# Neighbourhood attention: values stationary in two column halves, softmax weights divided before they are transposed

## What was changed

- The value product of a query tile is turned round: the 64 value columns of a head are the stationary operand and the 128 transposed queries move. Two heads write the two halves of the partitions of one PSUM bank, by two column halves of the array, in turn. The product comes out transposed already, so the closing transposes and the tile `n_o` go. It is made for two heads at once, in even steps, ahead of the transposes.
- The division moves from the output to the exponentials: a reciprocal and a multiply in place for each unit, on VectorE, between the exponential and the transposes.
- The split of the last quarter of two weight chunks is made one step sooner, on VectorE the splits come at the end of a step, and the copies out of the dense products behind the division in all steps but one.

```diff
--- before.py
+++ after.py
@@ -215,8 +215,8 @@
 
 
 
-NA_SPLITS = [((0, 1, 2, 3), ("s", 0)), ((4, 5, 6, 6), ("qk", 1)), ((8, 9, 10, 11), ("qk", 3)),
-             ((14, 15, 16, 17), ("v", 5)), ((19, 20, 21, 22), ("nqk", 1)), ((23, 24, 25, 26), ("nqk", 3))]
+NA_SPLITS = [((0, 1, 2, 2), ("s", 0)), ((4, 5, 6, 6), ("qk", 1)), ((8, 9, 10, 11), ("qk", 3)),
+             ((14, 15, 16, 17), ("v", 5)), ((19, 20, 21, 21), ("nqk", 1)), ((23, 24, 25, 26), ("nqk", 3))]
 
 
 def na_pieces(u, more):
@@ -242,24 +242,22 @@
         dense = None
     before = NA_DENSE.get(u - 1)
     ready = before[0] if before and before[1][-1] == 1 and (more or before[0][0][0] != "n") else None
-    return part(u), part(u - 2), part(u - 3), part(u - 4), dense, ready
+    return part(u), part(u - 2), part(u - 4) if u % 2 == 0 else None, part(u - 4), dense, ready
 
 
 def na_keys(more):
     keys = []
     for u in range(NA_STEPS):
-        score, trans, out, close, dense, _ = na_step(u, more)
+        score, trans, out, _, dense, _ = na_step(u, more)
         if score:
             keys.append(("s", u))
+        if out and out[1] == 0:
+            keys.append(("o", out[0]))
         if trans:
             keys.append(("pt", u - 2))
-        if out and out[1] == 0:
-            keys.append(("o", out[0]))
-        if close and close[1] == QUAD - 1:
-            keys.append(("tr", close[0]))
         if dense and dense[1][0] == 0:
             keys.append(dense[0])
-    place = {"s": [0, 1], "pt": [2, 3], "o": [4, 5], "tr": [4, 5]}
+    place = {"s": [0, 1], "pt": [2, 3], "o": [4, 5]}
     seen = {}
     out = []
     for k in keys:
@@ -351,7 +349,6 @@
         n_b = put("n_b", [P, 2, 3 * P], 93)
         n_p = put("n_p", [P, 2, 3 * P], 168)
         n_pt = put("n_pt", [P, 2, 3 * P], 171)
-        n_o = put("n_o", [P, 2, 256], 174)
         n_w = [put(f"n_w{f}", [P, 2, 2048], kb, F32R) for f, kb in enumerate((48, 176))]
         ident = sb("ident", [P, P])
         ident16 = sb("ident16", [P, P], BF16)
@@ -524,6 +521,7 @@
         ple_gated = [sem(f"ple_gated{l}") for l in range(2)]
         na_high, na_mask = sem("na_high"), sem("na_mask")
         na_bias, na_exp = [sem(f"na_bias{g}") for g in range(2)], sem("na_exp")
+        na_weights, na_upper = sem("na_weights"), sem("na_upper")
 
         def fill(pe, phase, key, i=0):
 
@@ -1302,7 +1300,7 @@
 
             def attended(t):
 
-                drained(act, "nal", ("tr", t))
+                drained(act, "nal", ("o", t))
                 nc.scalar.copy(xt[0][:, :, t * P:(t + 1) * P], n_ot[:, :, t * P:(t + 1) * P]).then_inc(na_th, 1)
 
             def attention(phase, q, i):
@@ -1331,7 +1329,8 @@
                         high_of_chunk(act, ph, c, i, pieces=[k])
                     if close and close[1] == QUAD - 1:
                         t = close[0]
-                        b, done = filled(act, phase, ("tr", t), i)
+                        act.wait_ge(na_upper, at(t + 1, TT, q))
+                        b, done = filled(act, phase, ("o", t), i)
                         nc.scalar.copy(n_ot[:, bass.ds(q * 2, 2), t * P:(t + 1) * P],
                                        b[:, 0:2 * P].rearrange("p (f n) -> p f n", f=2)).then_inc(done, 1)
                     if phase == "nal" and u in NA_ATTENDED:
@@ -1708,7 +1707,7 @@
 
             def attention(phase, q, i):
                 for u in range(NA_STEPS):
-                    score, trans, out, close, product_now, _ = na_step(u, phase == "na")
+                    score, trans, out, _, product_now, _ = na_step(u, phase == "na")
                     if u == 0:
                         prompt_ready(pe, ("nqk", 3), q)
                     if u == 3:
@@ -1728,30 +1727,31 @@
                                                         start=(qk == kk == 0), stop=(kk == 1))
                                 if kk == 1:
                                     last.then_inc(full, 1)
-                    if trans:
-                        v = u - 2
-                        pe.wait_ge(na_exp, at(v + 1, len(units), q))
-                        transposes(phase, ("pt", v),
-                                   [n_p[:, v % 2, k * P:(k + 1) * P] for k in range(NA_KEYS[trans[0]][1])], i)
                     if out:
-                        v = u - 3
+                        v = u - 4
                         t, h = out
                         k0, nk, _ = NA_KEYS[t]
                         if h == 0:
                             o_bank, o_full = fill(pe, phase, ("o", t), i)
                             if t >= 2:
                                 drained(pe, phase, ("v", k0 + nk - 1), i)
-                        drained(pe, phase, ("pt", v), i)
-                        for k in range(nk):
-                            last = nc.tensor.matmul(o_bank[:, h * NA_DH:(h + 1) * NA_DH], n_pt[:, v % 2, k * P:(k + 1) * P],
-                                                    n_v[:, k0 + k, h * NA_DH:(h + 1) * NA_DH],
-                                                    start=(k == 0), stop=(k == nk - 1))
-                        if h == QUAD - 1:
-                            last.then_inc(o_full, 1)
-                    if close and close[1] == QUAD - 1:
-                        t = close[0]
-                        drained(pe, phase, ("o", t), i)
-                        transposes(phase, ("tr", t), [n_o[:, t % 2, k * P:(k + 1) * P] for k in range(2)], i)
+                        for k in range(2):
+                            drained(pe, phase, ("pt", v + k), i)
+                        last = [None, None]
+                        for j in range(nk):
+                            for k in range(2):
+                                last[k] = nc.tensor.matmul(o_bank[k * NA_DH:(k + 1) * NA_DH, h // 2 * P:(h // 2 + 1) * P],
+                                                           n_v[:, k0 + j, (h + k) * NA_DH:(h + k + 1) * NA_DH],
+                                                           n_pt[:, (v + k) % 2, j * P:(j + 1) * P],
+                                                           start=(j == 0), stop=(j == nk - 1))
+                        if h == QUAD - 2:
+                            last[0].then_inc(na_upper, 1)
+                            last[1].then_inc(o_full, 1)
+                    if trans:
+                        v = u - 2
+                        pe.wait_ge(na_weights, at(v + 1, len(units), q))
+                        transposes(phase, ("pt", v),
+                                   [n_p[:, v % 2, k * P:(k + 1) * P] for k in range(NA_KEYS[trans[0]][1])], i)
                     if product_now and u != 2 * QUAD:
                         dense(*product_now, phase, chunk_of(product_now[0], phase, q, i), i)
 
@@ -2223,21 +2223,11 @@
 
             def attention(phase, q, i):
                 for u in range(NA_STEPS):
-                    score, trans, _, close, _, ready = na_step(u, phase == "na")
+                    score, trans, _, _, _, ready = na_step(u, phase == "na")
                     if phase == "nal" and u - 1 in NA_ATTENDED:
                         attended(NA_ATTENDED[u - 1])
-                    if ready:
+                    if ready and u == 2 * QUAD:
                         product_out(phase, ready, i)
-                    if close and close[1] == QUAD - 1:
-                        t = close[0]
-                        b, done = filled(dve, phase, ("o", t), i)
-                        chain.link(v.reciprocal(rden[:], den[:, t % 2, :]))
-                        v.tensor_tensor(n_o[:, t % 2, :].rearrange("p (h d) -> p h d", h=QUAD),
-                                        b[:, 0:256].rearrange("p (h d) -> p h d", h=QUAD),
-                                        rden[:].rearrange("p (h a) -> p h a", a=1).broadcast_to([P, QUAD, NA_DH]),
-                                        ALU.mult).then_inc(done, 1)
-                    for ph, c, k, _ in na_pieces(u - 1, phase == "na"):
-                        low_of_chunk(dve, ph, c, i, pieces=[k])
                     if score:
                         t, h = score
                         g = int(t >= 2)
@@ -2254,13 +2244,25 @@
                                                accum_out=nmx[:, u % 2:u % 2 + 1]).then_inc(done, 1)
                         if u + 1 < len(units):
                             masked(u + 1, q)
+                    if 1 <= u <= len(units):
+                        t, h = units[u - 1]
+                        w = NA_KEYS[t][1] * P
+                        dve.wait_ge(na_exp, at(u, len(units), q))
+                        hold(dve)
+                        chain.link(v.reciprocal(rden[:, h:h + 1], den[:, t % 2, h:h + 1]))
+                        v.tensor_scalar(n_p[:, (u - 1) % 2, 0:w], n_p[:, (u - 1) % 2, 0:w], rden[:, h:h + 1], None, ALU.mult)\
+                            .then_inc(na_weights, 1)
+                    if ready and u != 2 * QUAD:
+                        product_out(phase, ready, i)
                     if trans and u % 2 == 1:
```

(4 more changed lines are left out.)

## The program it belongs to

```python
s = jnp.einsum('bhnid,bhanjd->bhniaj', q_r, k_rows).astype(F32) + bias
p = jax.nn.softmax(s.reshape(B, NA_HEADS, n_cb, NA_Q_COLS, kr * NA_BAND_COLS), axis=-1)
p = p.reshape(s.shape).astype(v.dtype)
o = jnp.einsum('bhniaj,bhanjd->bhnid', p, v_rows)
```

## Baseline

| | before |
|---|---|
| median of 3 runs | 2486.73 us (2486.14 to 2489.03) |
| the profiled execution | 2483.04 us |
| its span in the trace | 2481.3 us |
| TensorE matmul busy | 2391.4 us (96%) |
| VectorE busy | 1717.5 us (69%) |
| ScalarE busy | 1342.2 us (54%) |
| mean granted TensorE clock | 0.986 |

### Profiler output for the unedited kernel

The page is one execution under the profiler, slowest core; times in us unless marked ns, Lnnn a source line. Parts: engine busy times, 40 slices in busy tenths (PEclk is TensorE's granted clock), DMA queues, the critical chain, the costliest instruction groups (busy, mean ns, idle before and its releaser), DMA issues.

```text
span 2481.3 us, 33679 instructions
## 1 busy us (share of the span) xinstructions
PE 2391.4 (96%) x11982; PEld 1967.2 (79%) x11982; DVE 1717.5 (69%) x1845; ACT 1342.2 (54%) x1454; POOL 296.3 (12%) x360
## 2 busy tenths in 40 slices
PE   8999999999979999999999999998879999999997
PEld 6878788677768888888878888887668888888876
DVE  6455455345779888888866556555478888888864
ACT  4223223122457777777764444444247777777762
POOL 1000000000111111111111101000111111111011
PEclk9999999999989999999999999998989999999999
DMA  6424324222499999999970523232399999999941
GB/s 236 127 71 137 112 89 141 68 92 86 170 360 399 389 389 390 396 391 394 359 184 22 138 84 93 90 89 77 120 343 394 395 390 390 389 396 394 345 135 43
DMA packets 210962, 577.28 MB, mean 233 GB/s; under 512 B 24385, under 2 KB 65857, under 8 KB 210753
## 3 DMA queue, kind: packets, MB, share of 16 engines
q1 hardware_dynamic: 193584, 526.35, 56.7%
q0 software_dynamic: 17296, 49.83, 7.9%
HBM read 547.80 MB, written 30.43 MB: 233 GB/s over the span
## 4 chain that ended last, share of the span: by engine, by line
PE 91%; DVE 3%; DMA 3%; ACT 1%; issue 1%; POOL 0%; SPq 0%; DVEq 0%; POOLq 0%; ACTq 0%
PE bank L1558 42%; PE bank L1444 37%; PE bank L1373 5%; PE bank L1381 4%; PE bank L1746 2%; PE bank L1726 1%; DMA rows_normed<-xn_late 1%; DVE d_parts L615 1%; DMA m_x<-rows_normed,idx_t 0%; DMA resid<-in_x_sample 0%; DMA rows_summed<-m_y,idx_out 0%; DMA raw<-in_ret_w_in 0%; DVE top_i L1946 0%; DVE m_at L1948 0%; DMA resid<-rows_summed 0%
## 5 line engine op out<-in xcount | busy, mean ns | idle before, releaser
L2080 DVE TENSOR_TENSOR w_parts<-wt,w_parts 128x2048 fp32r<-128x2048 f32 x384 | 874.5, 2289 | 134.7 <-ACT w_parts L1135 125.8
L1135 ACT CAST w_parts<-wt 128x2048 fp32r<-128x2048 f32 x384 | 734.3, 1913 | 195.9 <-PE bank L1558 185.4
L1558 PE MATMUL bank<-w_parts,m_xt 128*128 128x512 f32 x2976 | 689.3, 390 | 2.1 <-ACT m_y L1193 2.1
L1558 PEld LDWEIGHTS bank<-w_parts,m_xt 128*128 128x128 f32 x2976 | 556.1, 188 | 117.5 <-issue 2.9
L1444 PE MATMUL bank<-d_parts,xt 128*128 128x512 f32 (+1 forms) x1872 | 388.7, 364 | 5.0 <-DVE d_parts L615 5.0
L1558 PE MATMUL bank<-w_parts,m_hidt 128*128 128x512 f32 x1632 | 383.4, 394 | 2.8 <-DVE m_hidt L2072 2.8
L1444 PEld LDWEIGHTS bank<-d_parts,xt 128*128 128x128 f32 x1872 | 316.4, 190 | 62.2 <-issue 7.0
L1558 PEld LDWEIGHTS bank<-w_parts,m_hidt 128*128 128x128 f32 x1632 | 306.4, 189 | 66.5 <-issue 3.3
L615 DVE TENSOR_TENSOR d_parts<-raw,d_parts 128x512 fp32r<-128x512 f32 (+1 forms) x168 | 216.9, 1299 | 166.6 <-ACT d_parts L606 166.1
L606 ACT CAST d_parts<-raw 128x512 fp32r<-128x512 f32 (+1 forms) x168 | 183.8, 1105 | 245.8 <-PE bank L1444 237.2
L1444 PE MATMUL bank<-xt,d_parts 128*128 128x256 f32 (+1 forms) x1536 | 284.7, 341 | 8.4 <-DVE d_parts L615 3.1
(11 more groups left out here) (186 smaller groups left out, 2064.6 us busy)
## 6 DMA issues: line engine op xcount, KB each, us to landing
wt<-in_exp_w_gate SPq DMA_DIRECT2D x128, 1024.0 KB, 12.9
wt<-in_exp_w_up SPq DMA_DIRECT2D x128, 1024.0 KB, 12.8
wt<-in_exp_w_down SPq DMA_DIRECT2D x128, 1024.0 KB, 12.4
raw<-in_ret_w_in SPq DMA_DIRECT2D x32, 1024.0 KB, 5.1
raw<-in_na_w_in SPq DMA_DIRECT2D x24, 1024.0 KB, 5.4
raw<-in_ret_w_in SPq DMA_DIRECT2D x32, 512.0 KB, 4.6
raw<-in_ret_w_out SPq DMA_DIRECT2D x16, 1024.0 KB, 5.2
raw<-in_ple_w_gate SPq DMA_DIRECT2D x8, 1024.0 KB, 8.5
```

The costliest lines, as they stand in the source:

```text
L1135: nc.scalar.copy(w_parts[c % RING][:, 0, :], wt[:, place // 2, place % 2 * 2048:place % 2 * 2048 + 2048])\
L1558: last = nc.tensor.matmul(b[:, :], lhs[x][:, 2 * k + j, :], w[:, part, j, f * HALF:(f + 1) * HALF], start=(k == j == 0 and x == part == 0) ...
L2080: v.tensor_tensor(w_parts[c % RING][:, 1, :], wt[:, k // 2, k % 2 * 2048:k % 2 * 2048 + 2048], w_parts[c % RING][:, 0, :].bitcast(F32), AL ...
```

## On the chip

The edit saved 1.2% of the run time.

The changed kernel took 2457.54 us (2456.45 to 2460.67, 4 runs) against 2487.64 us (2486.14 to 2489.03) of the kernel before on the same chip: 30.1 us less, ratio 0.988 with a 95% interval of 0.9865 to 0.9895. The profiled execution took 2456.45 us, its span is 2454.8 us, 26.5 us under the span before, at the same mean clock (0.985 for 0.986).

A forecast was written before the change was run, and what follows sets the result against it. The prediction took TensorE to bound the attention passes. Closing 15 us plus value product 18, less 12 for tiling changes and 3 for division, gave 18 us saved: 2468 us, range 2453 to 2486.

The forecast's parts named there:

- TensorE bounds the attention: Attention passes: TensorE's matmuls busy 76 of 80 us in the second pass, VectorE 47, ScalarE 38; time taken from TensorE counts.
- The closing: 15 us credited: End of query tiles: 48 closing transposes (10.1 us) and 11.7 us of TensorE idle before them go; 15 us credited.
- The value product: 18 us, less 12 us for tiling changes, 6 us net: Four passes, 448 value matmuls: turning them round saves 18 us; 48 added tiling changes of about 0.25 us cost 12 us.
- a case that I priced at 30 us: Value product: both column halves run at the same time, saving about 30 us; one after another, some 9 us.
- The extra change of tiling: One more array tiling change in each pair of heads: about 0.25 us each, 48 of them 12 us.
- The splits: "hide part of it": Earlier splits of weight chunks: said to hide part of the cost of VectorE's added division; no size given.
- The division: hidden in the first three passes, 3 us in the last: VectorE divides all weights, about 9 us more a pass net; fits under TensorE's time in three passes, 3 us charged in the last.
- The strongest rival: Attention passes: VectorE's order delays scores and weight parts, halves don't overlap; about 12 us added, 2499 us; slower given 0.08.

## Review

### Why the direction was right and the size too small

The kernel ended at 2457.5 us where 2468 was forecast: inside the range of 2453 to 2486, but 30 us saved instead of 18. The main cause is the value product: with two heads at the same time in two column halves of the array it takes some 18 us less over the four passes, its tiling changes included, where I had put 6. The division, in turn, cost about three times what I had put.

**TensorE bounds the attention.** Right. The whole gain, 26.5 us between the two traces, lies in the attention passes, and it went with TensorE: in a looped pass 6.2 us less busy and 1.9 us less idle, 8.1 us together, while VectorE's busy time rose from 48.35 to 54.53 us.

**The closing: 15 us credited.** Nearly right. The kernel before with the closing transposes and the division left out took 13.1 us less, 3.6 us a looped pass and 6.1 us in the last. It would have been more, but TensorE then waited longer for weight parts (2.4 us a pass for 1.0). In the traces its whole attention is 15.6 us shorter.

**The value product: 18 us, less 12 us for tiling changes, 6 us net.** This is the step that failed, and the main cause of the measured outcome. I read the old spacing as 0.13 us, by dividing the length of a group by its count, though a group ends with the drain of its last matmul. The loads stood 0.11 us apart ((0.75 - 0.19) / 5), the same as the 0.11 us in which 128 columns stream by the float32 matmuls of 512 columns (0.44 us each). So product after product next to nothing was to be saved, and what was saved came from the two column halves working at the same time, a case that I priced at 30 us and then averaged away. After the change the instructions start on average 0.055 us apart ((0.88 - 0.28) / 11), in twos: two start 0.007 us apart and the next two 0.109 us later, so each half runs at the old pace. The Trainium skill says of such tiles (TensorEngine Tiling (Array Packing), Key Properties) that different ones can execute weight loads and matmuls in parallel; the 0.007 us between the starts of the two halves agree. A pair of heads with three key tiles went from 1.34 to 0.81 us, and the product's busy time from 63.9 to 36.6 us. Counted by the spacings, the 448 instructions took some 50 us before (0.112 us each) and take 31.5 us with their tiling change (32 pairs at 0.58 us, 16 at 0.81): an estimate of 18.5 us net instead of 6. The order of the halves matters: with all products of one half issued ahead of the other's, groups of twelve took 1.15 us instead of 0.88, with the same loads and columns, and the attention 3.3 us more. A run without any overlap was not made, so its full price, an estimated 24 us (448 x 0.109 / 2), rests on the spacings.

The extra change of tiling was sized too high. I had taken for its price the gap of 0.25 us in the weight loads behind the scores. But that gap is 0.25 us behind scores of 384 columns and 0.13 us behind scores of 256, so streaming time is in it. The time from one matmul's start to the next tells more: it is 0.203 us across the change behind the values and 0.109 us within one half, and behind a dense matmul of 256 columns 0.209 us with a change and 0.120 us without. That is about 0.09 us a change, an estimated 4.5 us for 48, not 12. The same section of the Trainium skill (Key Properties) says that changing the mode, not merely the tile, drains the engine; the 0.09 us agree.

The Trainium skill also has the time of a weight load go by its columns, not its rows (TensorE: Matmul & The Clock Gate, LDWEIGHTS (loading the stationary operand)). Here a load of 128 columns took 0.191 us, of 128 columns in 64 rows 0.185 us, and of 64 columns 0.136 us, which agrees in kind, though half the columns did not take half the time. That the shorter load is what lets the loads keep up with two halves was not tested.

Taken as one block, the turned product, the new order of VectorE and the earlier splits are worth 25.9 us: the difference between the kernel before without its closing (2472.5 us) and the changed kernel without its division (2446.6 us). In the traces the attention of the two differs by 23.4 us. The wait for weight parts is in this block: it fell from 2.4 to about 1.0 us a pass.

**The splits: "hide part of it".** Far too little said. With the two quarters split at their old steps the changed kernel saved only 11.0 us of 30.1. Alone, in the kernel before, the earlier splits saved 4.8 us. They are no gain of their own of that size; they are what lets the gain arrive. A faster TensorE reaches the dense product sooner, and VectorE, which now splits behind score, mask, division and copy, has the last quarter ready later; at the old step TensorE waited 4.2 us a pass for weight parts, at the new one 0.6. The wait cost more than itself: behind it the granted clock fell to 0.50 for some 3.4 us, and twelve matmuls took 4.61 us instead of 3.01. Together that is 5.2 of the 5.4 us by which a looped pass grew. With the split put back to the start of VectorE's step, still at the old steps, 16.6 us were saved: a part of the wait turned into one for the copies of transposed weights. So it isn't the place within the step alone; how the rest divides between VectorE's added work and TensorE's faster pace no run separates.

**The division: hidden in the first three passes, 3 us in the last.** Too small. Without it the kernel took 8.9 us less, and its attention in the trace 12.4 us. Each looped pass was 2.2 us shorter, though VectorE is busy only 54.5 of 77 us there: TensorE waits for divided weights (1.4 us a pass), and 0.7 us of its busy time went too, for which no run shows the reason. The last pass was 5.8 us shorter; there the products that fill TensorE fall away, and the longer chain is seen: 3.8 us of it are idle time of TensorE, 1.9 us are busy time, at a granted clock of 0.93 with the division and 0.96 without. Still, the changed kernel's last pass is 3.3 us shorter than the old one: the closing had cost 6.1 us in it, about what the division costs now, and the value product is shorter.

**The sum** of measured parts is 13.1 + 25.9 - 8.9 = 30.1 us by construction of the three steps; as each is a difference of medians with some 4 us of spread, the parts are good to that. The attention in the traces splits as 15.6 + 23.4 - 12.4 = 26.6 us. So the forecast's terms missed in both directions and partly cancelled: the product with the order and the splits brought 20 us more than the 6 put down, the closing 2 us less and the division cost 6 us more. The strongest rival, the passes at VectorE's pace and 2499 us, didn't come about. But the delay of weight parts that it named is real: with the two quarters split one step later the kernel took 2474.6 us, and two thirds of the gain were gone.

### What to carry to other kernels

When two possible mechanisms price a term at 9 and at 30 us, don't average: find which of the two holds, here by the spacing of the instructions' starts and not by the length of a merged group. Where an engine is made faster, list what it will reach sooner and who must have that ready; a producer one step late took two thirds of the gain here, and moving it cost nothing (alone it saved 4.8 us). A wait of the bound engine can also cost more than its own length, when its clock falls behind it. An engine that is busy 70% of a pass can still hold up the bound one, here by 2 us a pass.

### What the runs showed of the hardware that was not expected

- Two column halves of the array overlap even when fed in runs of four instructions for one half and then four for the other (0.66 us for eight, as when alternating; the second half starts 0.013 us after the first), but not completely in runs of six and six (1.15 us for twelve against 0.88; the second half starts 0.275 us after the first, when three of the first six have started).
- A change between row halves, column halves and the full array adds about 0.09 us from one matmul's start to the next (0.203 us against 0.109 behind the values, 0.209 against 0.120 behind dense matmuls of 256 columns). The gap in the weight loads is wider (0.17 us behind the values, 0.13 or 0.25 us behind scores of 256 or 384 columns).
- Behind a wait of 1.88 us TensorE's granted clock stood at 0.50 for some 3.4 us, though the engine was busy again; twelve matmuls took 4.61 us there instead of 3.01.
- A multiply in place by a per-partition scalar took 0.354 us for 256 and 0.420 us for 384 float32 columns, 0.04 and 0.03 us more than I had estimated from the 0.68 us for 896.
